# Expert products as four column quarters of the array

## The chip, the cores and the metric

The kernel runs on one core of a Trainium2 chip. The metric is device microseconds of one execution. Two timed executions of the kernel before took 2088.74 and 2086.46 us, median 2087.6 us.

## The reference, cut to what matters

Two transformer blocks in float32 on 512 tokens of width 1024. Each of three layers ends with a mixture of 16 experts; the other parts (delta rule, gating unit, two attentions) are not touched by the change. What an expert computes:

```
combine = weights of the top 2 experts inside the top group, per token      # (512, 16)
a = einsum('td,edf->tef', t, w_gate)          # t: (512, 1024), w_gate: (16, 1024, 256)
u = einsum('td,edf->tef', t, w_up)
hidden = silu(a) * u * combine[..., None]
out = einsum('tef,efd->td', hidden, w_down)   # w_down: (16, 256, 1024)
```

All numbers are float32, and so are the operands of the products.

## The kernel before, in words

Everything is written by hand, engine by engine, with semaphores; no scheduler sets the order. TensorE (PE) works through one list of products from the first to the last instruction. VectorE and ScalarE take results out of the eight PSUM banks.

The expert stage stands three times in the program, once for each layer, and is unrolled over 16 experts `e`. Each expert gets one tile of up to 128 token rows, gathered from DRAM by index. On PE an expert is made of these pieces:

- `gate_up(e)` (L1638 to L1641): 8 matmuls, one for each block `k` of 128 input features. The stationary operand is `xgT[:, k, :]`, 128 rows (features) by 128 columns (tokens); the moving operand is 512 wide, 256 gate and 256 up columns of the weights. All 8 add up in one PSUM bank of 128 partitions (tokens) by 512.
- `turn_h(e)` (L1643 to L1646): 2 transposes of 128 by 128, through the whole array, after ScalarE's silu (L1659) and VectorE's product with up (L1662).
- `down(e)` (L1648 to L1652): 2 output halves of 512 columns by 2 blocks `k`, 4 matmuls with `hT[:, k, :]` (128 by 128) as the stationary operand. Each half has a bank.
- `turn_x(e)` (L1629 to L1634): 8 transposes, for experts 0 and 1 of a layer alone (`N_WHOLE` is 2); for later experts VectorE turns the rows (L1904).

The body of expert `e` is `gate_up(e)`, then for `e` = 0 the `turn_x(1)`, else `down(e - 1)`, then `turn_h(e)`. After expert 15 a last `down(15)` follows. So in the long run PE does: 8 products of gate and up, 4 products of down of the expert before, 2 transposes. A branch for experts with over 128 tokens (L1689 on) follows; it has products of its own that the change leaves as they are, and no row of the trace comes from it.

Each semaphore signal of a piece hangs on its last matmul. The weights of an expert (2 MB gate and up, 1 MB down) come by DMA into four slots, issued by ScalarE's queue when a slot's last reader has signalled.

A float32 matmul leaves two LDWEIGHTS records (PEld) and two MATMUL records (PE) in the trace: the 384 products of L1640 stand there as 768. A transpose leaves one of each.

Of the kernel before, what the change touches and what calls it, by code (L numbers as in the profile page):

```python
# [23 lines left out]
P = 128  # L24
# [99 lines left out]
def build(nc, D, OUT, stop=None):  # L124
# [3 lines left out]
    KD = DM // P  # L128
# [10 lines left out]
    KF = FF // P  # L139
# [4 lines left out]
    with ctx:  # L144
# [7 lines left out]
        bank = [ctx.enter_context(nc.psum_tensor(f"bank{i}", [P, BANK], F32)) for i in range(N_BANKS)]  # L152
# [167 lines left out]
        def span(t, half=BANK):  # L320
            return slice(t * half, (t + 1) * half)
# [964 lines left out]
        def moe(outT, gain, shift, gate_w, up_w, down_w, group_w, group_b, expert_w, expert_b, x_tok, y_in, early, late=None, mod=None):  # L1286
# [53 lines left out]
            xg, xgT = half(work[:, 3 * 4096 + 2048:4 * 4096], DM), [a.rearrange("p (k n) -> p k n", k=KD) for a in half(buf[1][:, 0:2048], DM)]  # L1340
# [6 lines left out]
            with nc.Block() as block:  # L1347
# [259 lines left out]
                hT = [a.rearrange("p (k n) -> p k n", k=KF) for a in half(buf[1][:, 3072:3072 + 2 * KF * P], KF * P)]  # L1607
                yg = half(buf[2][:, 0:2048], DM)
                w_gu = [ring[i][:, :].rearrange("p (g k n) -> p k g n", g=2, k=KD) for i in range(2)]
                w_dn = [ring[2 + i][:, 0:KF * DM].rearrange("p (k n) -> p k n", k=KF) for i in range(2)]  # L1610
# [17 lines left out]
                def turn_x(eng, e, par, pair):  # L1628
# [4 lines left out]
                            last = nc.tensor.transpose(bank[h][:, j * P:(j + 1) * P], eighth(xg[par], k), ident[:, :])  # L1633
                    last.then_inc(M_xT.sem, 1)  # L1634

                gu_sum = [bank[2 + i][:, :].rearrange("p (g n) -> p g n", g=2) for i in range(2)]

                def gate_up(e, par):  # L1638
                    for k in range(KD):
                        last = nc.tensor.matmul(gu_sum[par], xgT[par][:, k, :], w_gu[par][:, k, :, :], start=(k == 0), stop=(k == KD - 1))  # L1640
                    last.then_inc(M_gu.sem, 1)  # L1641

                def turn_h(e, par):  # L1643
# [4 lines left out]
                def down(e, par):  # L1648
                    for h in range(2):
                        for k in range(KF):  # L1650
                            last = nc.tensor.matmul(bank[5 + h][:, :], hT[par][:, k, :], w_dn[par][:, k, span(h)], start=(k == 0), stop=(k == KF - 1))  # L1651
                    last.then_inc(M_down.sem, 1)  # L1652

                def keep_x(par, h):
# [96 lines left out]
                def _(pe):  # L1751
                    def body(e, par, pair, first=False, second=False, last=False):
                        before = pair if par else pair - 1
                        pe.wait_ge(W.landed[par], land(ids[2 * par], pair))
                        pe.wait_ge(M_keep["dve"].sem, v(M_keep["dve"], e))
                        if e < N_WHOLE:
                            pe.wait_ge(M_keep["act"].sem, v(M_keep["act"], e))
                        gate_up(e, par)
                        if e + 1 < N_WHOLE:
                            turn_x(pe, e + 1, 1 - par, pair)  # L1760
                        if not first:
                            pe.wait_ge(W.landed[2 + 1 - par], land(ids[2 * (1 - par) + 1], before))
                            pe.wait_ge(M_hkept.sem, v(M_hkept, e - 1))
                            if not second:
                                for m in M_y:
                                    pe.wait_ge(m.sem, v(m, e - 2))
                            down(e - 1, 1 - par)
                        pe.wait_ge(M_h.sem, v(M_h, e))
                        turn_h(e, par)
# [8 lines left out]
                    for m in M_y:  # L1778
                        pe.wait_ge(m.sem, v(m, NE - 2))
                    down(NE - 1, 1)  # L1780
                    extra(pe, extra_pe)
                    for i in range(2 * NE):
# [202 lines left out]
        class Combine:  # L1985
# [157 lines left out]
            def layer_norm(self, dve, t):  # L2143
# [4 lines left out]
                DV.done(nc.vector.scalar_tensor_tensor(out=x, in0=x, scalar=r, in1=ln2_b, op0=ALU.mult, op1=ALU.add), ("bias", t))  # L2148

        rows_a = moe(yT, buf[4][:, 0:DM], buf[4][:, DM:2 * DM], D["expert_w_gate"][0], D["expert_w_up"][0], D["expert_w_down"][0],  # L2150
                     D["router_group_w"][0], D["router_group_b"], D["router_expert_w"][0], D["router_expert_b"], resid, y_in, range(1), late=ln2_loads, mod=0)

# [180 lines left out]
        def experts_b(l, outT):  # L2333
            home, early = (y_in, range(1)) if l == 0 else (y_last, range(T))
            return moe(outT, None, None, D["moe_w_gate_2"][l], D["moe_w_up_2"][l], D["moe_w_down_2"][l], D["moe_w_grp_2"][l], D["moe_b_grp_2"][l:l + 1, :],
                D["moe_w_rt_2"][l], D["moe_b_rt_2"][l:l + 1, :], h_tok2, home, early, mod=l + 1 if l == 0 else None)
# [865 lines left out]
```

## Time and profile before

| | |
|---|---|
| time, median of 2 | 2087.6 us (2086.46 to 2088.74) |
| span of the profiled execution | 2089.7 us |
| PE busy | 2004.7 us, 96% |
| DVE, ACT, POOL busy | 965.4, 441.4, 361.3 us |
| L1640 gate and up, records and busy time | 768, 340.3 us |
| L1651 down, records and busy time | 384, 172.8 us |

The profiled execution has no time of its own beside its span of 2089.7 us; that lies 2.1 us over the median of the two timed ones. In a timeline or a chain a piece's length must be taken from its start to the start of the next piece: the busy time of a MATMUL record includes the way out of the array, in which the next one already runs.

### The profile page before, as it was taken

The numbers are of one execution on the slowest core, as the hardware profiler recorded it, in microseconds if no ns is written. First come the engines' busy times: TensorE is split into PE (matmuls) and PEld (weight loads), VectorE is DVE, ScalarE is ACT, GpSimd is POOL, SyncE is SP. The second block draws the span as 40 slices with busy tenths as digits, with TensorE's granted clock in tenths as the row PEclk, the third lists the DMA queues.
The fourth block names the chain that finished last, engine by engine and source line by source line (L and its number), as shares of the span: only waits on it lengthen the run. The fifth ranks groups of instructions, "written<-read, shape, count | busy, mean of one in ns | idle before, by whom it ended". The sixth has DMA issues, their size and how long they took to land. (4 is left out here: it accounts for less than half of the span.)

```text
span 2089.7 us, 20494 instructions
## 1 busy us (share of the span) xinstructions
PE 2004.7 (96%) x7434; PEld 1071.0 (51%) x7434; DVE 965.4 (46%) x1776; ACT 441.4 (21%) x1063; POOL 361.3 (17%) x540
## 2 busy tenths in 40 slices
PE   8999999999999999999899999999998999999995
PEld 4444444578874444444445446454445557544442
DVE  3444534567673024333454556253344467444333
ACT  1112111023241001100241126220004446320000
POOL 1000000000002000334200026103331003203333
PEclk9999999999999999999998999999999999999997
DMA  6223365610022134699715861138994120046996
GB/s 197 81 97 131 115 248 181 212 72 2 1 65 91 66 103 161 227 408 401 293 63 210 323 220 52 44 140 318 402 393 169 64 103 1 3 161 224 373 379 243
DMA packets 125750, 367.53 MB, mean 176 GB/s; under 512 B 28028, under 2 KB 33432, under 8 KB 113104
## 3 DMA queue, kind: packets, MB, share of 16 engines
q1 hardware_dynamic: 79744, 177.28, 23.9%
q10 hardware_dynamic: 30432, 157.30, 19.3%
q0 software_dynamic: 15472, 31.61, 4.3%
q8 instruction: 62, 1.02, 0.2%
q14 instruction: 40, 0.33, 0.0%
HBM read 339.79 MB, written 43.55 MB: 183 GB/s over the span
## 5 line engine op out<-in xcount | busy, mean ns | idle before, releaser
L1640 PE MATMUL bank<-ring,work 128*128 128x512 f32 x768 | 340.3, 596 | 3.3 <-DVE work L1656 3.3
L1640 PEld LDWEIGHTS bank<-ring,work 128*128 128x128 f32 x768 | 143.1, 191 | 166.7 <-issue 166.7
L1939 POOL DMA_INDIRECT work<-x_rows,small x168 | 169.6, 1010 | 267.2 <-DVE work L1904 202.6
L1651 PE MATMUL bank<-ring_halves,work 128*128 128x512 f32 x384 | 172.8, 593 | 4.0 <-DVE work L1665 4.0
L2443 PE MATMUL bank<-ring,featT 128*128 128x512 f32 x384 | 170.0, 603 | 1.6 <-DVE small L2535 1.6
L1368 PE MATMUL bank<-ring,work 128*128 128x512 f32 x384 | 168.2, 598 | 3.0 <-PEq L1184 1.0
L432 PE MATMUL bank<-featT,ring 128*128 128x512 f32 x384 | 168.7, 593 | 2.4 <-DMA ring<-in_w_in 2.4
L1662 DVE TENSOR_TENSOR work<-work,bank 128x256 f32<-128x256 f32 x48 | 20.2, 421 | 280.1 <-ACT work L1659 280.1
L2443 PEld LDWEIGHTS bank<-ring,featT 128*128 128x128 f32 x384 | 73.9, 194 | 93.9 <-issue 92.2
L1651 PEld LDWEIGHTS bank<-ring_halves,work 128*128 128x128 f32 x384 | 72.7, 190 | 95.1 <-issue 95.1
L1368 PEld LDWEIGHTS bank<-ring,work 128*128 128x128 f32 x384 | 72.8, 192 | 92.3 <-issue 92.3
L432 PEld LDWEIGHTS bank<-featT,ring 128*128 128x128 f32 x384 | 71.2, 190 | 83.3 <-issue 80.8
L531 PE MATMUL bank<-ring,featT 128*128 128x512 f32 x256 | 110.4, 593 | 0.9 <-PEq L412 0.9
L1659 ACT ACTIVATE work<-bank 128x256 f32<-128x256 f32 x48 | 18.4, 384 | 412.6 <-PE bank L1640 412.6
L1904 DVE STREAM_TRANSPOSE work<-work 128x1024 f32<-128x1024 f32 x42 | 85.1, 2027 | 0.0
L1085 PE MATMUL bank<-ring,featT 128*128 128x512 f32 x192 | 83.3, 593 | 1.0 <-PEq L815 1.0
L531 PEld LDWEIGHTS bank<-ring,featT 128*128 128x128 f32 x256 | 48.5, 190 | 61.4 <-issue 61.4
L286 DVE SCALAR_TENSOR_TENSOR ring_halves<-ring_halves,ismall 128x1024 f32<-128x1024 f32 x48 | 61.6, 1283 | 37.6 <-DMA ring_halves<-in_w_ada 34.1
L453 DVE TENSOR_SCALAR work<-bank,small 128x512 f32<-128x512 f32 x24 | 18.0, 751 | 105.3 <-PE bank L432 105.3
L1085 PEld LDWEIGHTS bank<-ring,featT 128*128 128x128 f32 x192 | 36.1, 190 | 44.7 <-issue 44.7
L1193 PE MATMUL bank<-ring,work 128*128 128x512 f32 x128 | 55.5, 593 | 0.9 <-PEq L1074 0.9
L690 PE MATMUL bank<-ring,work 128*128 128x512 f32 x128 | 55.3, 592 | 0.0
(472 smaller groups left out, 2859.2 us busy)
## 6 DMA issues: line engine op xcount, KB each, us to landing
ring<-in_w_in SPq DMA_DIRECT2D x15, 2048.0 KB
ring<-in_moe_w_gate ACTq DMA_DIRECT2D x28, 1024.0 KB
ring<-in_moe_w_up ACTq DMA_DIRECT2D x28, 1024.0 KB
ring_halves<-in_moe_w_down ACTq DMA_DIRECT2D x28, 1024.0 KB, 10.2
ring_halves<-in_w_ada SPq DMA_DIRECT2D x48, 512.0 KB, 6.9
y_rows<-work ACTq DMA_DIRECT2D x48, 512.0 KB
ring<-in_expert_w_gate ACTq DMA_DIRECT2D x14, 1024.0 KB
ring<-in_expert_w_up ACTq DMA_DIRECT2D x14, 1024.0 KB
```

Of the source, the lines that this page charges most:

```text
L286: DV.done(nc.vector.scalar_tensor_tensor(out=acc, in0=w, scalar=c_cols[:, k:k + 1], in1=acc, op0=ALU.mult, op1=ALU.add), ("slab", i))
L432: last = nc.tensor.matmul(bank[b % 4][:, :], w[:, k, (b % 4) * P:(b % 4 + 1) * P], featT[:, k, :], start=(k == 0), stop=(k == KD - 1))
L531: last = nc.tensor.matmul(uv_bank(j)[:, :], featT[:, k, t * P:(t + 1) * P], w[:, k, :], start=(k == 0), stop=(k == KD - 1))
L690: last = nc.tensor.matmul(six(16 + j)[:, :], gatedT[:, t, k, :], w[:, k, :], start=(k == 0), stop=(k == KD - 1))
L1085: last = nc.tensor.matmul(zg_bank(j)[:, :], featT[:, k, t * P:(t + 1) * P], w[:, k, :], start=(k == 0), stop=(k == KD - 1))
L1193: last = nc.tensor.matmul(bank[j][:, :], oT[:, k, t * P:(t + 1) * P], w[:, k, :], start=(k == 0), stop=(k == KD - 1))
L1368: last = nc.tensor.matmul(bank[j % 4][:, :], outT[:, k, t * P:(t + 1) * P], w[:, k, :], start=(k == 0), stop=(k == KD - 1))
L1640: last = nc.tensor.matmul(gu_sum[par], xgT[par][:, k, :], w_gu[par][:, k, :, :], start=(k == 0), stop=(k == KD - 1))
L1651: last = nc.tensor.matmul(bank[5 + h][:, :], hT[par][:, k, :], w_dn[par][:, k, span(h)], start=(k == 0), stop=(k == KF - 1))
L1904: nc.vector.transpose(xgT[par].rearrange("p k (s b) -> p s k b", s=NQ), xg[par].rearrange("p (s a k) -> p s k a", s=NQ, k=KD)).then_inc(M_ ...
L1939: nc.gpsimd.indirect_dma_start(out=xg[par][:, s * QD:(s + 1) * QD], out_offset=None, in_=x_quarters, in_offset=bass.IndirectOffsetOnAxis(a ...
L2443: last = nc.tensor.matmul(f_bank(j)[:, :], featT[:, k, t * P:(t + 1) * P], w[:, k, :], start=(k == 0), stop=(k == KD - 1))
```

## The change

`gate_up` and `down` issue, in place of each matmul of 128 stationary columns, four matmuls of 32 stationary columns each. Quarter `c` takes 32 of the tokens as stationary columns and writes the 32 PSUM partitions of these tokens. The moving operand is the same 512 columns for all four. The quarters of one `k` are issued one after the other, before the next `k`. Signals stay on the last matmul of a piece; transposes, waits, evictions and DMAs are as before.

```diff
+                N_COLS = 4
+                columns = [slice(i * P // N_COLS, (i + 1) * P // N_COLS) for i in range(N_COLS)]
                 gu_sum = [bank[2 + i][:, :].rearrange("p (g n) -> p g n", g=2) for i in range(2)]
 
                 def gate_up(e, par):
                     for k in range(KD):
-                        last = nc.tensor.matmul(gu_sum[par], xgT[par][:, k, :], w_gu[par][:, k, :, :], start=(k == 0), stop=(k == KD - 1))
+                        for c in columns:
+                            last = nc.tensor.matmul(gu_sum[par][c], xgT[par][:, k, c], w_gu[par][:, k, :, :], start=(k == 0), stop=(k == KD - 1))
                     last.then_inc(M_gu.sem, 1)
...
                 def down(e, par):
                     for h in range(2):
                         for k in range(KF):
-                            last = nc.tensor.matmul(bank[5 + h][:, :], hT[par][:, k, :], w_dn[par][:, k, span(h)], start=(k == 0), stop=(k == KF - 1))
+                            for c in columns:
+                                last = nc.tensor.matmul(bank[5 + h][c, :], hT[par][:, k, c], w_dn[par][:, k, span(h)], start=(k == 0), stop=(k == KF - 1))
                     last.then_inc(M_down.sem, 1)
```

PE's list at the start of a layer's experts and in the steady steps, before (L1633 turn_x, L1640 gate_up, L1645 turn_h, L1651 down; the shape is that of the output, xN the products in a row):

```order
L1633 MATMUL bank<-ident,work 128x128 x8
L1640 MATMUL bank<-ring,work 128x512 x8
L1633 MATMUL bank<-ident,work 128x128 x8
L1645 MATMUL bank<-ident,work 128x128 x2
L1640 MATMUL bank<-ring,work 128x512 x8
L1651 MATMUL bank<-ring_halves,work 128x512 x4
L1645 MATMUL bank<-ident,work 128x128 x2
```

and the same place with the change (gate_up is L1643 there, turn_h L1648, down L1655):

```order
L1633 MATMUL bank<-ident,work 128x128 x8
L1643 MATMUL bank<-ring,work 32x512 x32
L1633 MATMUL bank<-ident,work 128x128 x8
L1648 MATMUL bank<-ident,work 128x128 x2
L1643 MATMUL bank<-ring,work 32x512 x32
L1655 MATMUL bank<-ring_halves,work 32x512 x16
L1648 MATMUL bank<-ident,work 128x128 x2
```

Nothing has changed places. 12 products a step have become 48, and each run of them now stands between transposes that use all 128 columns.

## Rows read from the trace of the kernel before

**Rows 1.** The page: span, PE's busy time; PE, clock, DMA in 40 slices.
```profile
span 2089.7 us, 20494 instructions
PE 2004.7 (96%) x7434; PEld 1071.0 (51%) x7434; DVE 965.4 (46%) x1776; ACT 441.4 (21%) x1063; POOL 361.3 (17%) x540
PEclk9999999999999999999998999999999999999997
```

**Rows 2.** The page's groups: xcount | busy us, mean ns | idle before, releaser.
```profile
L1640 PE MATMUL bank<-ring,work 128*128 128x512 f32 x768 | 340.3, 596 | 3.3 <-DVE work L1656 3.3
L1651 PE MATMUL bank<-ring_halves,work 128*128 128x512 f32 x384 | 172.8, 593 | 4.0 <-DVE work L1665 4.0
```

**Rows 3.** Chain that ended last, last layer: start us, us on the chain, piece.
```profile
1923.41 6.87 PE bank L1640 x16
1930.28 3.43 PE bank L1651 x8
1933.71 0.22 PE bank L1645 x2
1933.93 6.87 PE bank L1640 x16
```

**Rows 4.** Timeline of PE, first layer: start us, us with overlap, line, records.
```profile
900.40 0.38 PE L1645 MATMUL bank<-ident,work 128*128 128x128 f32 x2
900.62 7.03 PE L1640 MATMUL bank<-ring,work 128*128 128x512 f32 x16
907.49 3.60 PE L1651 MATMUL bank<-ring_halves,work 128*128 128x512 f32 x8
910.92 0.38 PE L1645 MATMUL bank<-ident,work 128*128 128x128 f32 x2
```

**Rows 5.** Timeline of PE at L442, products of 16 stationary columns.
```profile
189.95 0.60 PE L420 MATMUL bank<-ident,work 128*128 128x128 f32 x4
190.48 7.04 PE L442 MATMUL bank<-featT,work 128*16 128x512 f32 x16
197.45 0.66 PE L420 MATMUL bank<-ident,work 128*128 128x128 f32 x4
```

**Rows 6.** Timeline of PE in an attention (L2659 64 columns, L2671 64 rows).
```profile
1269.65 0.60 PE L2636 MATMUL bank<-ident,work 128*128 128x128 f32 x4
1270.18 0.66 PE L2659 MATMUL bank<-featT,work 128*64 128x128 f32 x8
1270.77 0.92 PE L2671 MATMUL bank<-work 64*128 64x384 f32 x4
1271.62 1.09 PE L2680 MATMUL bank<-ident,ring_halves 128*128 128x128 f32 x8
1272.64 0.88 PE L2659 MATMUL bank<-featT,work 128*64 128x128 f32 x12
1273.45 1.13 PE L2671 MATMUL bank<-work 64*128 64x512 f32 x4
1274.51 0.44 PE L2680 MATMUL bank<-ident,ring_halves 128*128 128x128 f32 x2
```

**Rows 7.** The same timeline a little later.
```profile
1275.32 1.09 PE L2659 MATMUL bank<-featT,work 128*64 128x128 f32 x16
1276.34 0.49 PE L2671 MATMUL bank<-work 64*128 64x128 f32 x4
```

**Rows 8.** PE's waits: us in total, times, longest.
```profile
PE bank L1651 <- DVE work L1665: 4.0, 3, 1.5
PE bank L1640 <- DVE work L1656: 3.3, 6, 0.8
```

**Rows 9.** Timeline of PE, second product of a layer, after its wait.
```profile
1902.13 7.10 PE L1640 MATMUL bank<-ring,work 128*128 128x512 f32 x16 [0.28 <-DVE work L1656]
1909.07 3.60 PE L1651 MATMUL bank<-ring_halves,work 128*128 128x512 f32 x8
```

**Rows 10.** Timeline of PE in the delta rule, products of 64 stationary columns.
```profile
469.63 1.14 PE L890 MATMUL bank<-work 64*64 64x64 f32 x16
470.70 0.49 PE L898 MATMUL bank<-state,work 128*128 128x128 f32 x2
```

**Rows 11.** The page's DMA queues: packets, MB, share of 16 engines.
```profile
q8 instruction: 62, 1.02, 0.2%
```

**Rows 12.** One steady step: us, busy of the engines, granted clock, DMA share, GB/s.
```profile
2007.60:2018.10 10.50, 10.50 (x27) 4.71 (x27) 3.96 (x6) 0.38 (x1) 3.97 (x5) 1.00 1.01 398
```

## The prediction

> **What bounds the kernel now.** I read the page first. PE is busy for 2004.7 of 2089.7 us, and its granted clock is at 0.9 or more in nearly all slices [rows 1]; the reader should see that whatever makes PE's list longer makes the kernel longer. Next the groups: the two lines that the change touches have 768 + 384 = 1152 MATMUL records and together idle for only 7.3 us before them [rows 2]. Then the chain of waits: through the experts of the last layer it runs on PE alone, 6.87 + 3.43 + 0.22 = 10.52 us a step, over and over [rows 3]; the timeline of the first layer has the same step [rows 4]. From start to start a record of 512 columns takes 6.87 / 16 = 0.429 us, and a transpose record 0.22 / 2 = 0.11 us [rows 4]. At the full clock of 2.4 GHz (1.00 in the steady step [rows 12]) 0.429 us is 1030 cycles for 512 columns, two a column. The 1152 records therefore hold 1152 x 0.429 = 494 us of the span, and the question is only what one round of four quarters takes.
>
> **Do quarters run side by side?** The kernel already has products that use a part of the array. L2659 issues pairs with 64 stationary columns each, whose outputs go to the lower and upper 64 partitions; its 16 records of 128 columns take 1276.34 - 1275.32 = 1.02 us [rows 7]. One after the other, at the 0.11 us that such a record takes in the full array, they would take 1.75 us. Two at a time they need 8 x 0.109 = 0.87, and 0.15 is left for what is priced below. So two column halves overlap fully, in float32.
>
> The quarters are issued in the order c0, c0', c1, c1', ... because each float32 product is two records. If a quarter's second record held back the quarters behind it, only neighbours (c0' with c1) could overlap. L2671 tells whether it does: two products of 64 rows each, one after the other in the list, four records of 512 columns. If the first product's second record had to start ahead of the second product's first, three stretches of 0.43 would stand behind each other, 1.28 us, with 0.2 for load and switch 1.48. It takes 1274.51 - 1273.45 = 1.06 us, which is 2 x 0.43 + 0.2, and the 384-wide one 1271.62 - 1270.77 = 0.85 = 2 x 0.32 + 0.21 [rows 6]. The first records of both products run together, and then the second ones. (The Trainium skill says otherwise: "TensorE: Matmul & The Clock Gate", Part 3, "The mechanism", has matmuls start and end in strict program order, only weight loads being pulled ahead. By that rule a round of four quarters would be five stretches, or four in the steady state, in place of two; that is the first rival, and this trace speaks against it for two tiles.)
>
> That it also holds for four quarters no row shows. The bounds: at best a round of eight records takes what the two records of a full product take, 0.859 us; at worst, all in a row, four times that. I take the best, since the nearest rows, pairs of tiles, lose nothing. What cannot get better is the stream itself: 16 stationary columns take 6.97 / 16 = 0.436 us a record [rows 5], and 64 columns 0.109 a pair [rows 7], the same as the full array. Fewer columns don't stream faster.
>
> **What is added.** Each step goes twice between the full array (transposes) and quarters. Prices, from start to start:
>
> - Into quarters, the full-array side waits to empty: four transposes before L442 take 190.48 - 189.95 = 0.53, where 4 x 0.11 = 0.44; so 0.09 [rows 5]. The same 0.53 stands before L2659 [rows 6].
> - First load of the quarters, no longer under another product: L442 takes 197.45 - 190.48 = 6.97 against 6.87 [rows 4, 5], which is 0.10, of it 0.09 for emptying before the transposes, so 0.01 for 16 columns. L2659's eight records: 1270.77 - 1270.18 = 0.59 = 4 x 0.109 + 0.09 + 0.06, so 0.05 to 0.06 for 64 columns [rows 6]. For 32 I take 0.025.
> - Starting the second stream of a pair costs under 0.01 in that sum; three more streams 0.02.
> - Back to the full array: 0.09 for emptying (L442 above), and the first transpose's load shows: L2680's eight records take 1272.64 - 1271.62 = 1.02 = 8 x 0.109 + 0.09 + 0.06 [rows 6], so 0.06.
>
> A steady step gets 0.09 + 0.025 + 0.02 + 0.09 + 0.06 = 0.285 us longer, 10.81 in place of 10.52. Counted by the list, a layer has 17 runs of quarters: gate_up(0), 15 times gate_up with down, down(15). In three layers: 51 entries, of which 6 + 3 stand behind a wait [rows 8]. There the array is empty anyway, and the load of 128 columns that shows today gets shorter: L1640 behind a wait takes 1909.07 - 1902.13 = 6.94, 0.07 more than 6.87 [rows 9], against 0.025. So 42 entries x 0.115 = 4.8; 9 x -0.05 = -0.4; 51 x 0.02 = 1.0; 48 returns to transposes x 0.15 = 7.2 (nothing follows the last down). **Sum: 12.6 us.** Signals come at the end of a piece as before, so silu, the product with up and the evictions move with PE, and the transposes still find their data.
>
> Costed at nothing: the issue of instructions. 3456 more records and their loads come in, eight and eight in 0.859 us, 0.107 us for a record with its load. In the delta rule 16 records of 64 columns take 1.07 us including 0.15 of switch and load, 0.058 each [rows 10], so PE is fed twice as fast as needed. They must be fetched too: the instruction queue moves 1.02 MB in 62 packets now [rows 11]; 6912 instructions more, at that queue's 1.02 MB for a program of some 16,000 on PE, are about 27 packets. It takes 0.2% of 16 engines' span, about 1.1 us a packet. If none of it were covered, 27 x 1.1 = 30 us; in the delta rule's denser list no idle time stands between records, so I take 0. In the expert stage the DMA engines are full, though (share 1.01, 398 GB/s [rows 12]); that is the difference, and it stays in the range. A longer step gives the weights more time, so their transfers stay covered.
>
> **Sum.** Against the profiled execution 2089.7 + 12.6 = 2102.3 us. That lies 2.1 us over the median of the timed ones, so the forecast is 2087.6 + 12.6 = **2100 us**. About 2% is what a measurement here can tell from no change; this is within it. Its own range: from 2086 (switches and loads hidden by something the rows don't show, and 1152 x 0.002 us of fixed time a record saved) to 2124 (switches and loads twice the 12.6, since four quarters are emptied and filled, and a third of the fetches uncovered).
>
> **Rivals.**
>
> 1. *Quarters overlap only in pairs (slower).* PE finds work for a free quarter by looking past what stands ahead. For a pair it must pass one record and its load. For the fourth quarter it must pass three second records and their loads. If it looks no further than in L2671, or holds strict order, a round takes twice as long: 1152 x 0.429 = 494 us more, 2594 us. For: nothing here shows more than two tiles. Against: L2671 shows that second records are passed at all. It decides from the third quarter on. Chance 0.07.
> 2. *The four streams share what they read.* Each quarter streams the same 512 columns for itself, four reads where there was one, while DMA writes at 398 GB/s [rows 12]. Pairs in L2659 have two such reads, at no loss. If only three are carried, a round takes 4/3: 165 us more, 2265; anything over 8.5% a round is over 2% of the time. Chance 0.07. (The Trainium skill, same page, "Measured speedup vs the span model", gives 2.38 for three column tiles and 3.07 for four row tiles. Taken as a rate, 4 / 3.07 = 1.30 a round would be an estimate of 149 us more. It is one isolated pack there, with its way in and out of the array; no run here shows it.)
> 3. *The change doesn't do what it says: no overlap.* Same moving operand or same bank keeps the quarters apart. Four times as long: 3 x 494 = 1482 more, 3582 us. L2659's pairs also share a bank and overlap. Chance 0.03.
> 4. *Faster.* To gain 2% (42 us), a record of a quarter must take 0.393 in place of 0.429, 2046 us. For: each quarter has its own stream, and loads are shorter. Against: L442 and L2659 stream no faster with 16 and 64 columns. Chance 0.03.
>
> The forecast keeps 0.80, and its own range is the range given: 2086 to 2124. So faster by over 2%: 0.03; within 2%: 0.80; slower: 0.07 + 0.07 + 0.03 = 0.17.
>
> **What the profile after would show.** 3072 records for gate and up, 1536 for down. In the timeline, gate_up's 64 records from start to the start of down in 6.9 us, down's 32 records in 3.55, the two transposes in 0.37 in place of 0.22; a step of 10.8 on the chain. If gate_up's run takes about 13.7 us, quarters go in pairs; 9 to 10 means shared reads; 27 none at all. If steps are right but single ones are long by about a microsecond, with PE idle for no releaser, it is the fetch of instructions. The forecast is wrong from a gate_up run of over 7.5 us on.

## The result and the profile after

The changed kernel took 2105.03 us (median of 2 runs, 2104.15 to 2105.91) against 2087.6 us. The ratio on record is 1.0086, with a 95% interval of [1.0057, 1.0115] (the two medians alone divide to 1.0083): slower, by less than 2%. Timed twice more beside the kernel before, with 4 and 6 executions, it came to 1.0064 [1.0047, 1.0081] and 1.0062 [1.0038, 1.0086]. The forecast was 2100 us, a ratio of 1.006.

The page of the profile after, header, PE, and the groups of the changed products (columns as in [rows 1, 2]):

```profile
span 2104.1 us, 27406 instructions
PE 2020.2 (96%) x10890; PEld 999.6 (48%) x10890; DVE 967.3 (46%) x1776; ACT 440.9 (21%) x1063; POOL 359.6 (17%) x540
q8 instruction: 89, 1.46, 0.3%
L1643 PE MATMUL bank<-ring,work 128*32 128x512 f32 x3072 | 346.5, 604 | 3.9 <-DVE work L1660 3.9
L1655 PE MATMUL bank<-ring_halves,work 128*32 128x512 f32 x1536 | 173.7, 592 | 3.7 <-DVE work L1669 3.7
```

Four times the records of [rows 2], in nearly the same busy time. The median record takes 592 ns on both lines, as before; the mean of 604 on L1643 holds the half-rate stretches told of below. 27 more packets of instructions came in (89 for 62), and the idle time before these lines is 7.6 us for the 7.3 before. The timeline of PE in the first layer, in steady steps (it answers to [rows 4]):

```profile
902.31 7.07 PE L1643 MATMUL bank<-ring,work 128*32 128x512 f32 x64
909.20 3.62 PE L1655 MATMUL bank<-ring_halves,work 128*32 128x512 f32 x32
912.75 0.44 PE L1648 MATMUL bank<-ident,work 128*128 128x128 f32 x2
913.12 7.07 PE L1643 MATMUL bank<-ring,work 128*32 128x512 f32 x64
```

From start to start: gate_up 909.20 - 902.31 = 6.89, down 912.75 - 909.20 = 3.55, the transposes 913.12 - 912.75 = 0.37; a step of 913.12 - 902.31 = 10.81 us, where [rows 4] has 10.52. The weight loads of the same place show the quarters side by side (PEld, start, length, count, idle before):

```profile
902.31 0.16 PEld L1643 LDWEIGHTS bank<-ring,work 128*32 128x32 f32 x8 [0.17 <-issue]
902.77 0.13 PEld L1643 LDWEIGHTS bank<-ring,work 128*32 128x32 f32 x4 [0.30 <-issue]
903.20 0.13 PEld L1643 LDWEIGHTS bank<-ring,work 128*32 128x32 f32 x4 [0.30 <-issue]
```

Eight loads come at the start (the second four go in behind the first), then four every 0.43 us: the four quarters move together, one record each. The chain that ended last has the same step (it answers to [rows 3]):

```profile
1923.27 7.00 PE bank L1643 x64
...
1934.08 7.00 PE bank L1643 x64
```

The chain puts borders between lines a little later than the timeline, since it goes by ends; the sum, 1934.08 - 1923.27 = 10.81, is the same.

### The profile page after: what moved, and what is told of

It reads as the page before. It is cut to its first block and busy times, and to the rows that moved or that the text cites. A ratio compares the mean times of both kernels' runs of the same rounds, so it can differ in the third digit from the quotient of the medians.

```text
span 2104.1 us, 27406 instructions
## 1 busy us (share of the span) xinstructions
PE 2020.2 (96%) x10890; PEld 999.6 (48%) x10890; DVE 967.3 (46%) x1776; ACT 440.9 (21%) x1063; POOL 359.6 (17%) x540
## 5 line engine op out<-in xcount | busy, mean ns | idle before, releaser
L1643 PE MATMUL bank<-ring,work 128*32 128x512 f32 x3072 | 346.5, 604 | 3.9 <-DVE work L1660 3.9
L1643 PEld LDWEIGHTS bank<-ring,work 128*32 128x32 f32 x3072 | 97.9, 111 | 217.5 <-issue 217.5
L1655 PE MATMUL bank<-ring_halves,work 128*32 128x512 f32 x1536 | 173.7, 592 | 3.7 <-DVE work L1669 3.7
L1368 PE MATMUL bank<-ring,work 128*128 128x512 f32 x384 | 166.5, 593 | 3.0 <-PEq L1184 1.1
L1368 PEld LDWEIGHTS bank<-ring,work 128*128 128x128 f32 x384 | 72.2, 190 | 91.2 <-issue 91.2
L1655 PEld LDWEIGHTS bank<-ring_halves,work 128*32 128x32 f32 x1536 | 50.8, 110 | 116.2 <-issue 116.2
L1193 PE MATMUL bank<-ring,work 128*128 128x512 f32 x128 | 55.5, 593 | 0.9 <-PEq L1074 0.9
L690 PE MATMUL bank<-ring,work 128*128 128x512 f32 x128 | 55.3, 592 | 0.0
```

The source lines that it names most:

```text
L690: last = nc.tensor.matmul(six(16 + j)[:, :], gatedT[:, t, k, :], w[:, k, :], start=(k == 0), stop=(k == KD - 1))
L1193: last = nc.tensor.matmul(bank[j][:, :], oT[:, k, t * P:(t + 1) * P], w[:, k, :], start=(k == 0), stop=(k == KD - 1))
L1368: last = nc.tensor.matmul(bank[j % 4][:, :], outT[:, k, t * P:(t + 1) * P], w[:, k, :], start=(k == 0), stop=(k == KD - 1))
L1643: last = nc.tensor.matmul(gu_sum[par][c], xgT[par][:, k, c], w_gu[par][:, k, :, :], start=(k == 0), stop=(k == KD - 1))
L1655: last = nc.tensor.matmul(bank[5 + h][c, :], hT[par][:, k, c], w_dn[par][:, k, span(h)], start=(k == 0), stop=(k == KF - 1))
```

## The experiments

Theory: a round of four quarters takes what one full product takes; the loss is two switches a step between full array and quarters, each with its emptying and an open first load (a weight load that no running product covers). Main rival: the loss comes with the number of records (72 more pairs of load and matmul a step). Each profile's steady step is read from the timeline of PE near 935 us; a line number is that of the same piece in the kernel run. Edits are shown against the changed kernel, unless said otherwise.

**The change again, twice.** No edit.

> The change once more, for its ratio and a second profile. Theory (switches between full array and quarters cost 0.285 us a step, rounds of four cost nothing): a steady step of 10.81 us, of it 6.89 from gate_up to down, 3.55 from down to the transposes, 0.37 for these; ratio to before 1.006 to 1.008. If the 3 to 5 us by which the first product of a layer was longer belong to the change, they return in the same layers; if they are a matter of how the clock's half-rate stretches fall, the first products of the three layers come out differently, and 7 to 10 us each is possible.

> The change a third time, beside more runs of the kernel before. Steps 10.81 us. 48 steps' worth of switches are 12.6 us, ratio 1.006; with half-rate stretches as a matter of chance the ratio stays between 1.004 and 1.009. If they belong to the change (5 us on top), 1.0085 and the first gate_ups long in all layers.

Ratios 1.0064 and 1.0062 as given above; steps of 10.81 in both. The first gate_up of the layers took 7.00, 8.28, 9.90 us in one and 7.00, 8.34, 9.91 in the other. The kernel before was profiled again with them:

> The kernel before, unchanged, for a second profile. In its first profile the first gate_up of the three layers took 6.94, 9.24 and 6.94 us from start to start, in those of the change 8.56, 9.49, 9.95 and 7.00, 8.28, 9.90. If that is the place of the clock's half-rate stretches and no property of the change, this profile has other values than the first one, with a sum up to 8 us over 3 x 6.94 possible; steps stay at 10.52. If the change causes it, the values stay near 6.94, 9.24, 6.94. Ratio to before 1.000.

Its ratio to itself is 1.0001 [0.9985, 1.0016]; its span was 2084.1, where the first profile had 2089.7. Its first gate_ups took 8.64, 6.94 and 9.72 us, where the first profile has 6.94, 9.24, 6.94. The last of them in the timeline, and the window over it (us, busy, granted clock, DMA); the last row is the window of the same place in the first profile, where that gate_up took 6.94:

```profile
1883.19 1.28 PE L1633 MATMUL bank<-ident,work 128*128 128x128 f32 x8 [1.49 <-DMA work<-x_rows,ismall]
1885.31 9.89 PE L1640 MATMUL bank<-ring,work 128*128 128x512 f32 x16 [0.83 <-DVE work L1656]
1895.03 1.05 PE L1633 MATMUL bank<-ident,work 128*128 128x128 f32 x8
```
```profile
1885.30:1895.00 9.70, 9.70 (x16) 4.20 (x17) 3.48 (x17) 1.70 (x3) 4.02 (x4) 0.71 0.10 27
1893.30:1900.20 6.90, 6.89 (x16) 3.12 (x17) 3.48 (x17) 1.71 (x3) 4.03 (x4) 1.00 0.13 38
```

A granted clock of 0.71 is a mixture of the 2.4 and the 1.2 GHz level, after a place where PE had waited (1.49 us before the transposes, 0.83 us after them). The waits alone do not decide it: in the first profile the same two were 1.06 and 0.83 us and the clock stayed at 1.00, and the second layer of the second profile took 6.94 us after waits of 1.54 and 0.83. The changed kernel's third layer has the same thing:

```profile
1900.45 10.02 PE L1643 MATMUL bank<-ring,work 128*32 128x512 f32 x64 [0.83 <-DVE work L1660]
1910.41 1.16 PE L1633 MATMUL bank<-ident,work 128*128 128x128 f32 x8
```
```profile
1900.50:1910.40 9.90, 9.90 (x64) 2.61 (x64) 3.43 (x17) 1.70 (x3) 3.99 (x4) 0.70 0.09 26
```

So the place of the half-rate stretches differs from run to run with either kernel. Undisturbed, such a gate_up takes 6.94 us before and 7.00 with the change (0.09 to empty, and a shorter first load). Over three times that, the stretches cost 2.3 and 4.5 us in the two profiles before, 7.0, 4.2 and 4.3 in the three of the change. That they come without the change is shown. Whether it draws more of them stays open, and the single executions lean that way: the granted clock, a mean over the whole execution, was 0.9813 over six of the change beside 0.9833 over 29 of the kernel before in one comparison, 0.9833 over four beside 0.9839 over seven in the other, and 0.980 over the first two of the change. Over all, 0.0017 lower, which over 2090 us is some 3 us of lost time, an estimate.

**Halves in place of quarters.**

```diff
-                N_COLS = 4
+                N_COLS = 2
```

> Two halves of 64 stationary columns in place of four quarters: the same switches, 24 added record pairs a step in place of 72. Theory: first load 0.05 in place of 0.025, one second stream in place of three: step 10.81 to 10.83 us, time within 1 us of the change. Rival (the cost grows with the number of added records, 0.287 us for 72 of them): step 10.52 + 0.10 = 10.62 us, time 2092 to 2094.

```profile
936.64 7.09 PE L1643 MATMUL bank<-ring,work 128*64 128x512 f32 x32
943.56 3.60 PE L1655 MATMUL bank<-ring_halves,work 128*64 128x512 f32 x16
...
947.46 5.80 PE L1643 MATMUL bank<-ring,work 128*64 128x512 f32 x26
```

Step 947.46 - 936.64 = 10.82 us, ratio 1.0085 [1.0068, 1.0101]. A third of the added records costs as much as all of them; the rival's 10.62 is out. gate_up takes 6.92, 0.03 more than in quarters: the longer first load.

**Only gate and up, only down in quarters.**

```diff
                     for h in range(2):
                         for k in range(KF):
-                            for c in columns:
-                                last = nc.tensor.matmul(bank[5 + h][c, :], hT[par][:, k, c], w_dn[par][:, k, span(h)], start=(k == 0), stop=(k == KF - 1))
+                            last = nc.tensor.matmul(bank[5 + h][:, :], hT[par][:, k, :], w_dn[par][:, k, span(h)], start=(k == 0), stop=(k == KF - 1))
```

> Gate and up in quarters, down in full products. Two switches a step as before, but the way back leads to a float32 product whose first load of 128 columns shows (0.107 us) in place of a transpose's (0.06). Theory: 0.09 + 0.025 + 0.02 + 0.09 + 0.107 = 0.33, step 10.85 us, more than the change although fewer products are cut; time 2104 to 2107. Rival (number of records, 48 of 72): step 10.71 us, 2097 us. If gate_up in quarters is a little slow in each round, also below the change.

```profile
934.79 7.07 PE L1643 MATMUL bank<-ring,work 128*32 128x512 f32 x64
941.79 3.70 PE L1654 MATMUL bank<-ring_halves,work 128*128 128x512 f32 x8
945.33 0.38 PE L1648 MATMUL bank<-ident,work 128*128 128x128 f32 x2
945.64 7.07 PE L1643 MATMUL bank<-ring,work 128*32 128x512 f32 x64
```

The other way round, down's loop is as in the change and gate_up's as before:

```diff
                     for k in range(KD):
-                        for c in columns:
-                            last = nc.tensor.matmul(gu_sum[par][c], xgT[par][:, k, c], w_gu[par][:, k, :, :], start=(k == 0), stop=(k == KD - 1))
+                        last = nc.tensor.matmul(gu_sum[par], xgT[par][:, k, :], w_gu[par][:, k, :, :], start=(k == 0), stop=(k == KD - 1))
```

> Down in quarters, gate and up in full products. Two switches a step. Theory: 0.09 + 0.025 + 0.02 + 0.09 + 0.06 = 0.285, step 10.81 us, as the change, with a third of its quarters; time 2101 to 2104. Rival (number of records, 24 of 72): step 10.62 us, 2092 to 2094.

```profile
938.17 7.03 PE L1642 MATMUL bank<-ring,work 128*128 128x512 f32 x16
945.13 3.64 PE L1654 MATMUL bank<-ring_halves,work 128*32 128x512 f32 x32
...
948.98 4.46 PE L1642 MATMUL bank<-ring,work 128*128 128x512 f32 x10
```

Steps of 945.64 - 934.79 = 10.85 and 948.98 - 938.17 = 10.81 us, both as the theory has them; ratios 1.0084 [1.0062, 1.0107] and 1.0082 [1.0059, 1.0105]. Fewer quarters do not cost less. Down in full products after quarters takes 945.33 - 941.79 = 3.54, the 3.43 of [rows 4] and 0.11 for its open first load of 128 columns.

**No switch in the steady step.** turn_h too in quarters, as products with the identity:

```diff
                     for k in range(KF):
-                        last = nc.tensor.transpose(bank[4][:, k * P:(k + 1) * P], h_tok[par][:, k * P:(k + 1) * P], ident[:, :])
+                        for i, c in enumerate(columns):
+                            last = nc.tensor.matmul(bank[4][c, k * P:(k + 1) * P], h_tok[par][:, k * P + c.start:k * P + c.stop], ident[:, :], start=True, stop=True)
```

> The change, and turn_h too in quarters of 32 stationary columns, as products with the identity in place of transposes, so that no steady step leaves the quarters. Theory: the 0.285 us a step go, and the turn takes 4 rounds x 0.11 = 0.44 us in place of 0.22: step 10.30 + 0.44 = 10.74 us, time 3 us below the change. Rival (number of records): 14 more records a step on top of the change's 0.287, and 0.22 for the longer turn: step 11.03 to 11.09 us, 10 to 12 us above the change.

```profile
939.95 7.08 PE L1643 MATMUL bank<-ring,work 128*32 128x512 f32 x64
946.82 3.64 PE L1656 MATMUL bank<-ring_halves,work 128*32 128x512 f32 x32
950.25 0.65 PE L1649 MATMUL bank<-ident,work 128*32 128x128 f32 x16
950.68 2.79 PE L1643 MATMUL bank<-ring,work 128*32 128x512 f32 x24
```

gate_up 6.87 and down 3.43, exactly the full array's [rows 4]; the turn 0.43; a step of 10.73. With 86 more pairs of records a step than before, all that remains of the loss in the step is the longer turn. The ratio is 1.0028 [1.0018, 1.0039], 6 us; the steps alone, 48 x 0.21, would be 10. The mean granted clock was 0.9855 over the ten executions, and 0.9836 over the fourteen of the kernel before beside them; 0.0019 of 2090 us is 4 us, an estimate, and as much as is missing. Why the clock was higher here is not shown. Against the change the run is 7 us faster, of which the steps explain 48 x 0.08 = 4; its profile had short half-rate stretches (first gate_ups 7.00, 7.01, 8.67). It stays slower than the kernel before.

**The switch by itself.** In the kernel before, one small product between gate_up and down, with 32 stationary columns (shown) or with 128:

```diff
+                            nc.tensor.matmul(bank[7][0:32, 0:32], ident[:, 0:32], ident[:, 0:32], start=True, stop=True)
                             down(e - 1, 1 - par)
```

> The kernel before, with one float32 product of 32 stationary columns by 32 moving ones, into a bank that nobody reads there, between gate_up and down of each step (45 times). It leaves out nothing. It is the two switches by themselves. Theory: 0.09 to empty, 0.025 load, two short records of 0.03 to 0.06, 0.09 to empty, 0.107 for down's first load: 0.37 to 0.43 us a step, 17 to 19 us in all. Rival (a switch costs nothing by itself, the loss is in the quarters): the two short records alone, 0.1 us a step, 5 us.

> As the run with 32 stationary columns, but with 128: no switch. Two records whose loads of 128 columns follow each other: 0.11 us each as at L1427 (16 records in 1.85 us), 0.22 us a step, 10 us in all. By the theory the switches make the difference, so this is 7 us or more faster than the one with 32 columns; by the rival it is slower than it, since its loads are longer.

```profile
933.42 7.03 PE L1640 MATMUL bank<-ring,work 128*128 128x512 f32 x16
940.39 0.25 PE L1767 MATMUL bank<-ident 128*32 128x32 f32 x2
940.57 3.70 PE L1651 MATMUL bank<-ring_halves,work 128*128 128x512 f32 x8
...
944.32 7.03 PE L1640 MATMUL bank<-ring,work 128*128 128x512 f32 x16
```
```profile
934.06 7.03 PE L1640 MATMUL bank<-ring,work 128*128 128x512 f32 x16
940.93 0.30 PE L1767 MATMUL bank<-ident 128*128 128x32 f32 x2
...
944.80 7.03 PE L1640 MATMUL bank<-ring,work 128*128 128x512 f32 x16
```

With 32 columns the step is 944.32 - 933.42 = 10.90, with 128 it is 10.74. The smaller load costs 0.38 us, the larger 0.22. gate_up is 6.97 long ahead of the switch and 6.87 without. Ratios 1.0092 [1.0072, 1.0112] and 1.0051 [1.0032, 1.0070], 19 and 11 us, where 45 steps give 17 and 10. If the loads made the difference, the 128 columns would be the dearer ones. So a switch costs by itself, without quarters of any use.

**How far PE looks ahead.** gate_up with the quarter as the outer loop, and with two and four blocks `k` for a quarter before the next one's turn:

```diff
-                    for k in range(KD):
-                        for c in columns:
+                    for c in columns:
+                        for k in range(KD):
                             last = nc.tensor.matmul(gu_sum[par][c], xgT[par][:, k, c], w_gu[par][:, k, :, :], start=(k == 0), stop=(k == KD - 1))
```

> gate_up alone with the quarter as the outer loop: all 8 blocks of quarter 0 (32 loads and records), then quarter 1, and so on; the same work. It shows how far ahead in its list PE finds work for a free quarter. If it looks about 32 places on or more, at least two quarters run side by side: gate_up's run takes 7 to 14 us. If it looks only over what the change needs (12 places), quarters meet only at their borders: 4 x 6.87 less the overlaps, 25 to 27 us, and the time is some 48 x 19 = 900 us longer.

```profile
924.59 21.31 PE L1643 MATMUL bank<-ring,work 128*32 128x512 f32 x61
945.31 0.63 PE L1655 MATMUL bank<-ring_halves,work 128*32 128x512 f32 x3
...
946.60 0.59 PE L1643 MATMUL bank<-ring,work 128*32 128x512 f32 x1
```

And its weight loads:

```profile
924.59 0.14 PEld L1643 LDWEIGHTS bank<-ring,work 128*32 128x32 f32 x2 [0.17 <-issue]
925.05 0.11 PEld L1643 LDWEIGHTS bank<-ring,work 128*32 128x32 f32 x1 [0.32 <-issue]
...
929.34 0.11 PEld L1643 LDWEIGHTS bank<-ring,work 128*32 128x32 f32 x1 [0.32 <-issue]
929.77 0.14 PEld L1643 LDWEIGHTS bank<-ring,work 128*32 128x32 f32 x3 [0.32 <-issue]
```

The run took 2838.5 us (one execution, as each of the two further orders below), 752 more than the kernel before. Neither end of my expectation held: from gate_up's first to its last record's start are 946.60 - 924.59 = 22.0 us, between the 14 of a long look ahead and the 25 of a short one. Loads come singly, one every 0.43 us, up to the 13th of quarter 0 (929.34); at 929.77 three come, the 14th and the first two of quarter 1. So quarter 1 starts when quarter 0 has four records left, one running and three waiting. At 945.31 three quarters of down start at once beside the last quarter of gate_up. The third of them has five waiting records ahead of it in the list, three of gate_up's last quarter and one each of down's first two. The limit of three therefore is not one over all quarters. The two further runs were forecast from that:

> gate_up alone: each quarter gets two blocks k (four records) before the next quarter's turn, and so on over 8 blocks. In the run with the quarter outermost, quarter 1 began when quarter 0 had four records left, one running and three waiting. Theory: that is what each quarter can hold by itself (one running, three waiting), whatever the others hold. Then four records of quarter 0 fit, and all four quarters run abreast: gate_up's run is 6.9 us as in the change, step 10.8. Rival: PE passes three waiting records in all. Then quarter 2 must pass six and starts later: gate_up's run takes 9 to 14 us.

```profile
935.97 7.14 PE L1644 MATMUL bank<-ring,work 128*32 128x512 f32 x64
942.86 3.69 PE L1656 MATMUL bank<-ring_halves,work 128*32 128x512 f32 x32
...
946.84 7.14 PE L1644 MATMUL bank<-ring,work 128*32 128x512 f32 x64
```

> As before with four blocks k (eight records) for each quarter. Theory (each quarter holds one running and three waiting): a quarter's eight records let the next quarter in after four, so quarters start four records apart: 36 stretches of 0.43 us for gate_up's run, 15.4 us, as the same count gives 52 stretches, 22.3 us, for the quarter outermost, which took 22.4 to its last record's end. Rival (three in all): at most two quarters ever run side by side and mostly one, 20 us or more.

```profile
927.65 14.56 PE L1644 MATMUL bank<-ring,work 128*32 128x512 f32 x61
...
942.90 0.59 PE L1644 MATMUL bank<-ring,work 128*32 128x512 f32 x1
```

Two blocks: gate_up 942.86 - 935.97 = 6.89 us, step 10.87, 2103.47 us in all; four abreast. Four blocks: 942.90 + 0.43 - 927.65 = 15.7 us for 15.4 forecast, 2527.01 us in all. What a quarter holds by itself, one running and three waiting records, describes all three orders. The change's own order needs one waiting.

## Why the prediction was right

- **PE bounds, and 494 us are in question.** Right: the added time of a step is all on PE's list.
- **Four quarters run abreast at no loss.** Right, but it was the step without a row: the better of two bounds was taken, and only the runs show it. The run without switches shows it cleanest: 6.87 and 3.43 us. The rivals of pairs (13.7 us for gate_up), of shared reads (9 to 10) and of no overlap (27) are out, and so is the gain: no record got shorter. The second record of a product holds up only its own quarter, so the reading of L2671 [rows 6] was right, and the Trainium skill's strict order ("TensorE: Matmul & The Clock Gate", Part 3, "The mechanism") does not hold for these tiles: by it a round would have been 1.72 us, and eight of them take 6.89.
- **Fewer columns don't stream faster.** Right: 592 ns a record, and 6.87 / 8 = 0.859 us a round without switches, as for a full product.
- **0.285 us a step.** Measured 10.81 - 10.52 = 0.29. Part by part: gate_up 6.89 against 6.87, the first load, put at 0.025. Down 3.55 against 3.43, 0.09 to empty and 0.02 for three more streams. Transposes 0.37 against 0.22, 0.06 for the first load and 0.09 to empty. The small product gave the switch with none of the quarters' work, 0.38 us for 0.37 to 0.43 expected.
- **12.6 us in all.** The first layer, at full clock in both kernels, gives it whole. From its first transpose to the start of its last down (the kernel before, and the change's third profile):

```profile
847.65 1.05 PE L1633 MATMUL bank<-ident,work 128*128 128x128 f32 x7 [1.23 <-DMA work<-x_rows,ismall]
1017.45 1.96 PE L1651 MATMUL bank<-ring_halves,work 128*128 128x512 f32 x4 [0.94 <-DVE work L1665]
```
```profile
847.80 1.16 PE L1633 MATMUL bank<-ident,work 128*128 128x128 f32 x8 [1.20 <-DMA work<-x_rows,ismall]
1021.77 2.78 PE L1655 MATMUL bank<-ring_halves,work 128*32 128x512 f32 x24 [0.82 <-DVE work L1669]
```

  169.80 and 173.97 us: 4.17 a layer, 12.5 in three. The two later timings, 0.62 and 0.64% of 2088 us, are 13 us. Their intervals reach 3.5 us and more to either side, so they agree with the sum but do not test it so finely; the timelines do.
- **Instruction fetch at nothing.** Right: 27 packets more, as counted, and no stall; the run without switches fetches 32 more, and its gate_up and down are not longer than before. The room that the range kept for it was not needed.
- **What was off.** The first pair of profiles differs by 14.4 us and the first timing by 17.4. The first gate_up of the layers was 4.9 us longer in sum, through half-rate stretches of the clock, and the parts ahead of the first layer and between the second and third came out some 3 us shorter in sum. The prediction had no term for such stretches and no row on how much the kernel before varies. Its second profile is 5.6 us shorter than its first, and its later single executions lie between 2082.3 and 2096.1 us; medians of two, as in the first timing, can't be read to better than a few us. So the mechanism is what came true to 0.01 us a step; that the first timing fell within 5 us of 2100 is partly luck.
- **Sums.** The ends of the range were not added up exactly: 2087.6 - 2.3 is 2085.3, not 2086, and 2087.6 + 25.2 + 10 is 2122.8, not 2124. Nothing hangs on it.

## What to carry to other kernels

Cutting a product with 128 full stationary columns into column tiles gained nothing here, because the stream through the array has the same length (0.43 us a record of 512 columns); side by side it also cost nothing, so the bill of a step was the switches alone. Count the changes of tile shape in PE's list, at 0.09 us to empty the array plus the first load in the open, about 0.15 us each here, and keep pieces of one shape together. When tiles are meant to overlap, change tiles in the list after four records at most, which is as far as it went free here.

## What the runs showed that I had not expected

All orders tried fit one rule: a tile holds one running and three waiting records of its own, and PE goes on in its list until the next one doesn't fit. With 16 records a quarter gate_up took 22.4 us, with eight 15.7, with four or two 6.89. And first products of a layer, behind a wait of 0.83 us, ran at 6.94 or at up to 9.7 us in profiles of the same unchanged kernel, the granted clock over them being 1.00 or down to 0.71. That alone is up to 2.8 us a place, a fifth of what the change costs.
